# RMS norms: summing the squares over the channels on VectorE and one ones-matmul, in place of eight ones-matmuls

**Profiler page.** One profiled execution on the slowest core, in us unless ns is written; L12 is line 12 of the kernel. 1 busy time (PEld: TensorE's weight loads), 2 busy tenths in 40 slices (PEclk: granted clock), 3 DMA queues, 4 the chain that ended last, 5 costly groups with the idle time before them and its releaser, 6 DMA issues.

```text
span 3368.6 us, 35141 instructions
## 1 busy us (share of the span) xinstructions
PE 3137.5 (93%) x14243; PEld 2090.7 (62%) x14243; DVE 1314.7 (39%) x2070; ACT 737.2 (22%) x1396; POOL 16.6 (0%) x31
## 2 busy tenths in 40 slices
PE   7999999999899999968999978998999997899998
PEld 4888888778554444443433423446888845488886
DVE  2577667446662000140011022223545416164543
ACT  4334344220462010020000012331000025210001
POOL 0000000000000000000000000000000000000000
PEclk8999999999999999969999998999999998999999
DMA  5243444322101222129999961101222210112221
GB/s 212 107 188 132 157 183 181 118 95 75 57 14 50 77 79 84 65 95 420 406 407 414 407 270 50 63 16 59 89 87 85 91 77 26 50 62 89 82 93 50
DMA packets 64221, 451.54 MB, mean 134 GB/s; under 512 B 7264, under 2 KB 7280, under 8 KB 11216
## 3 DMA queue, kind: packets, MB, share of 16 engines
q1 hardware_dynamic: 61200, 439.38, 32.8%
q0 software_dynamic: 2080, 7.04, 0.7%
q10 hardware_dynamic: 800, 3.15, 0.3%
HBM read 445.34 MB, written 2.10 MB: 133 GB/s over the span
## 4 chain that ended last, share of the span: by engine, by line
PE 82%; DMA 6%; DVE 5%; ACT 3%; issue 1%; DVEq 1%; PEld 1%; PEldq 0%; SPq 0%; POOL 0%; ACTq 0%; POOLq 0%
PE PS L223 75%; DMA arena<-stream 3%; DMA ring<-stream 2%; PE PS L1377 1%; PE PS L1487 1%; PEld PS L223 1%; PE PS L1470 1%; DVE arena L1439 1%; DVE stat L1496 1%; ACT hT L318 1%; PE PS L1962 1%; PE PS L1942 1%; DVE stat L2276 0%; PE PS L1945 0%; PE PS L1626 0%
## 5 line engine op out<-in xcount | busy, mean ns | idle before, releaser
L223 PE MATMUL PS<-arena 128*128 128x256 f32 (+4 forms) x4192 | 818.0, 391 | 24.9 <-DMA arena<-stream 11.5
L223 PEld LDWEIGHTS PS<-arena 128*128 128x128 f32 (+1 forms) x4192 | 599.3, 182 | 242.4 <-issue 164.7
L223 PE MATMUL PS<-arena,ring 128*128 128x256 f32 (+1 forms) x2184 | 670.6, 465 | 2.6 <-ACT arena L1411 2.4
L223 PEld LDWEIGHTS PS<-arena,ring 128*128 128x128 f32 x2184 | 414.1, 190 | 242.2 <-issue 205.9
L223 PE MATMUL PS<-hT,ring 128*128 128x256 f32 (+1 forms) x1696 | 532.6, 471 | 28.4 <-ACT hT L318 20.9
L223 PEld LDWEIGHTS PS<-hT,ring 128*128 128x128 f32 x1696 | 326.2, 194 | 223.4 <-issue 185.2
L223 PE MATMUL PS<-ring,arena 128*64 128x512 f32 (+3 forms) x1344 | 254.3, 592 | 22.4 <-ACT arena L1773 8.9
L223 PEld LDWEIGHTS PS<-ring,arena 128*64 128x64 f32 (+2 forms) x1344 | 84.2, 128 | 164.6 <-issue 147.9
L1807 DVE TENSOR_TENSOR arena<-arena,PS 128x512 f32<-128x512 f32 x16 | 11.0, 687 | 414.7 <-PE PS L223 414.7
L223 PE MATMUL PS<-xT,arena 128*128 128x256 f32 x768 | 168.9, 379 | 0.0
L223 PEld LDWEIGHTS PS<-xT,arena 128*128 128x128 f32 x768 | 145.9, 190 | 20.6 <-issue 1.0
(11 more groups left out here) (278 smaller groups left out, 2811.8 us busy)
## 6 DMA issues: line engine op xcount, KB each, us to landing
ring<-stream SPq DMA_DIRECT2D x315, 1024.0 KB, 6.9
arena<-stream SPq DMA_DIRECT2D x96, 1024.0 KB, 9.6
arena<-stream SPq DMA_DIRECT2D x8, 512.0 KB, 4.9
arena<-x ACTq DMA_DIRECT2D x1, 2048.0 KB, 9.9
xT<-stream SPq DMA_DIRECT2D x2, 1024.0 KB, 15.7
arena<-arena POOLq DMA_DIRECT2D x16, 128.0 KB, 2.6
arena<-x POOLq DMA_DIRECT2D x2, 1024.0 KB, 6.8
out<-arena SPq DMA_DIRECT2D x4, 512.0 KB, 2.7
```

The costliest lines, as they stand in the source:

```text
L223: ins = nc.tensor.matmul(out_, lhsT, rhs, start=start, stop=stop_, **kw)
```

**Starting point.**

| what | value |
|---|---|
| measured time, median of 3 | 3367.57 us |
| profiled execution: own time / span | 3370.42 / 3368.6 us |
| granted TensorE clock, mean | 0.971 |
| TensorE matmul (PE) busy | 3137.5 us, 93% |
| VectorE (DVE) busy | 1314.7 us, 39% |
| ScalarE (ACT) busy | 737.2 us, 22% |
| chain that ended last | PE 82%, DMA 6%, DVE 5%, ACT 3% |

**Computes.**

```python
def rmsnorm(x, g):
    xf = x.astype(jnp.float32)
    y = xf * lax.rsqrt(jnp.mean(xf * xf, axis=-1, keepdims=True) + EPS)
    return (y * g).astype(x.dtype)

def modulate(h, g, shift, scale):
    return rmsnorm(h, g) * (1 + scale) + shift
...
    h = modulate(x, g, shift, scale)         # norms 0, 1, 2, 4, 7, 8, 9
    x = rmsnorm(x, final_norm_g)             # norm 3, end of the first block
    cq, ckv = rmsnorm(h @ w_dq, g_q), rmsnorm((h @ w_dkv)[..., :256], g_kv)   # norms 5, 6
    return rmsnorm_2(x, g_final)             # norm 10
```

**Patch.** VectorE adds blocks 1 to 7 of the squares to block 0, each as soon as its square is there, with a drain between the adds; then it signals a new semaphore, and TensorE multiplies the one summed block by the ones. All eleven norms are changed in this way. What else differs is the argument that hands the squares' tile to the function.

```diff
         def norm_pe(pe, use, sq, kt=KT, n=T):
-            for k in range(kt):
-                pe.wait_ge(n_sq, NSQ[use] + k + 1)
-                mm(PS[:, 7, 0:n], ones, sq[:, k, 0:n], k == 0, k == kt - 1, n_ss if k == kt - 1 else None)
+            pe.wait_ge(n_ac, use + 1)
+            mm(PS[:, 7, 0:n], ones, sq[:, 0, 0:n], True, True, n_ss)
...
-        def norm_dve(v, use, src, dst, g=None, kt=KT, n=T):
-
+        def norm_dve(v, use, src, dst, sq, g=None, kt=KT, n=T):
+
+            for k in range(1, kt):
+                v.wait_ge(n_sq, NSQ[use] + k + 1)
+                v.drain()
+                ins = nc.vector.tensor_tensor(sq[:, 0, 0:n], sq[:, 0, 0:n], sq[:, k, 0:n], ALU.add)
+            ins.then_inc(n_ac, 1)
             v.wait_ge(n_r, use + 1)
             v.drain()
             for k in range(kt):
...
-            norm_dve(v, 8, xT, hT)
+            norm_dve(v, 8, xT, hT, hT)
```

More of the change, by code:

```diff
@@ L198, in build @@
         mods_ok = sem("mods_ok")
-        n_sq, n_ss, n_r, n_h, n_mod = (sem(n) for n in ("n_sq", "n_ss", "n_r", "n_h", "n_mod"))
+        n_sq, n_ac, n_ss, n_r, n_h, n_mod = (sem(n) for n in ("n_sq", "n_ac", "n_ss", "n_r", "n_h", "n_mod"))
         x_ok = sem("x_ok")
@@ L473, in start_dve @@
             v.drain().then_inc(cs_ok, 1)
-            norm_dve(v, 0, x0, hT)
-            norm_dve(v, 1, cT, HC, n=TC)
+            norm_dve(v, 0, x0, hT, hT)
+            norm_dve(v, 1, cT, HC, HC, n=TC)
             v.wait_ge(ada_sel, ADA0 + 1)
@@ L1926, in mla_dve @@
         def mla_dve(v):
-            norm_dve(v, 5, cq, cq, lambda k: V[:, V_GQ + k:V_GQ + k + 1], kt=QT)
-            norm_dve(v, 6, ckv, ckv, lambda k: V[:, V_GKV + k:V_GKV + k + 1], kt=KVT)
+            norm_dve(v, 5, cq, cq, sqb, lambda k: V[:, V_GQ + k:V_GQ + k + 1], kt=QT)
+            norm_dve(v, 6, ckv, ckv, sqb, lambda k: V[:, V_GKV + k:V_GKV + k + 1], kt=KVT)
             v.wait_ge(t_cs, 1)
@@ L2311, in end_dve @@
         def end_dve(v):
-            norm_dve(v, 10, xT, xf, lambda k: V[:, V_GF + k:V_GF + k + 1])
+            norm_dve(v, 10, xT, xf, hT, lambda k: V[:, V_GF + k:V_GF + k + 1])
         block = ctx.enter_context(nc.Block())
@@ L2448, in _ @@
             residual_dve(v, G_OUT, 24, lambda j: mod[:, 16 + j:17 + j], fresh=True)
-            norm_dve(v, 2, xT, hT)
+            norm_dve(v, 2, xT, hT, hT)
             route_dve(v)
             experts_dve(v)
-            norm_dve(v, 3, xT, xT, lambda k: V[:, V_FN + k:V_FN + k + 1])
-            norm_dve(v, 4, xT, hT)
+            norm_dve(v, 3, xT, xT, hT, lambda k: V[:, V_FN + k:V_FN + k + 1])
+            norm_dve(v, 4, xT, hT, hT)
             angles_dve(v)
@@ L2457, in _ @@
             residual_dve(v, G_MWO, 32, lambda j: mod2[:, 16 + j:17 + j])
-            norm_dve(v, 7, xT, hT)
+            norm_dve(v, 7, xT, hT, hT)
             ff_dve(v, 0, 7)
-            norm_dve(v, 8, xT, hT)
+            norm_dve(v, 8, xT, hT, hT)
             swa_qkv_dve(v)
@@ L2463, in _ @@
             residual_dve(v, G_SWO, 40, lambda j: mod2[:, 64 + j:65 + j])
-            norm_dve(v, 9, xT, hT)
+            norm_dve(v, 9, xT, hT, hT)
             ff_dve(v, 1, 9)
```

**Effect.** The kernel needs nearly the same time, 0.26% more.

The changed kernel takes 3375.42 us (median of 7 runs, 3373.63 to 3382.29) against 3367.57 us: ratio 1.0026, 95% interval 1.0014 to 1.0038. The change costs about 8 us.

The account below looks back on a forecast made before the run. TensorE was taken to bound the kernel as a whole, with its sum the slow link inside a norm. Norm stretches of about -3.6 us and clock losses of about +8 gave net +4.4; forecast 3371.5 us, range 3362 to 3380.

Parts of the forecast that it names:

- Its sum, +4.4 us: Whole kernel: norm stretches about -3.6 us against clock losses of about +8 behind norms; net 0.13% slower.
- its faster end: Whole kernel: clock losses already there or hidden behind VectorE's weight sums or DMA; 3362 us, chance of faster 0.11.
- its own -3.6 us: All norm stretches: warm norms +1.5, norm 1 +2.5, the other counted norms -7.6 us.
- The norms' own stretches: First square to Ln in full-size norms: two squares, seven adds, handover, one matmul; 7.6 us warm or 8.45 cold.
- 6.1: Norms 2 to 10: warm 2, 8, 10 lose +1.5 us in all; 3, 4, 7, 9 and two short ones gain, -7.6.
- The first stage: Norm 1: its adds queue behind norm 0's eight multiplies on VectorE, +2.5 us.
- The clock behind the norms: Stages behind norms 2, 4, 5, 6 and 8: without matmuls as warm-up, 1 to 3 us lost each, about +8.

**Why the prediction was right in its number and wrong in its reasons.**

The forecast was 3371.5 us (3362 to 3380), a small loss; measured are 3375.42 us, ratio 1.0026 (1.0014 to 1.0038). (Its sum, +4.4 us, gives 3372.0 us; and its faster end, with the shorter norms alone, would be 3364.0 by its own -3.6 us and not 3362.) The main cause is norms 0 and 1, at the start of the kernel: with these two alone summed on VectorE the kernel took 3378.47 us, ratio 1.0026 (1.0014 to 1.0037), and with all but norm 1 summed, and TensorE's program filled up with one-column matmuls to its old length, 3369.76 us, ratio 0.9999 (0.9990 to 1.0008). Norm 1's adds wait behind norm 0's multiplies on VectorE, which makes norm 1 4.73 us longer (in the kernel with one-column fillers in both norms, norm 1 put back to its eight matmuls took 3373.76 us to 3369.76), and the shorter program of TensorE moves its code loads onto weight loads that the recurrence waits for, about 4 us. The other nine norms make no difference that can be measured: 0.9997 for six of them, 1.0007 for three, each interval with 1 in it.

- **The norms' own stretches: right, a little low.** The forecast worked out 7.6 or 8.45 us from seven adds and one matmul, and said that norms with TensorE warm lose and the others gain. Measured are 8.75 to 8.78 us in each full-size norm: adds at 0.77 in place of 0.75 us, a cold matmul of 2.07 in place of 1.9. Before, norms 2, 8 and 10 took 7.91 us and norms 3, 4, 7 and 9 took 9.6 to 10.4, so the signs came as forecast; norms 2 to 10 together gave 3.4 us where the forecast had 6.1. Which norms are warm is not fixed, though: with their eight matmuls kept, norm 10 took 9.57 us in another kernel and norm 9 7.91.
- **The first stage: seen, but mis-sized.** The forecast said that norm 1's adds queue behind norm 0's eight multiplies on VectorE, and gave +2.5 us; a gain of norm 0 stands nowhere in its sum. Norm 1 went from 5.26 to 9.99 us, +4.73; norm 0 gave 2.12 back. The sum also ended at the norm: TensorE idled 10 us, and the gemm behind took 3.64 for 1.92 us at half clock. From norm 0's first square to the first recurrence gemm the four kernels with norms 0 and 1 summed took 40.6 to 44.6 us, the three with both norms' eight matmuls 37.5 to 38.3. So the stage lost 3.0 us in the trace of the whole change, near the +2.5, and up to 7.0 in another. Of that spread 1.6 us is a group of 16 matmul records just ahead of the recurrence, which took 1.94 us at full clock with the whole change and 3.57 at half clock in the trace before and in the longest one.
- **The recurrence behind it: not in the sum at all.** It lost about 4 us more (1373.3 to 1374.2 against 1369.3 to 1370.2 us), though nothing in it was changed. The matmuls taken out of norms 0 and 1 shorten TensorE's program, so its loads of code come at other times, and now fall on weight loads that the heads wait for: 8.4 in place of 6.9 us for one load, 1.0 to 1.5 us of waiting each time. With one-column matmuls as fillers in the two norms the stretch fell to 1371.05 us. About 1 us of it stays; there the waits for the same loads are 1.4 us longer in all.
- **The clock behind the norms: wrong.** The forecast took 8 us for the stages behind norms 2, 4, 5, 6 and 8, which would start cold since the eight matmuls no longer warm TensorE up. From a norm's Ln to the next norm's first square, the stages behind norms 2, 4, 5 and 6 took 562.0, 51.7, 3.6 and 201.8 us before and 559.2, 51.2, 3.6 and 202.3 after. Behind norm 2 there was nothing to lose, as the granted clock over its first 16 us was at 0.54 already before (0.50 after). The loss behind norm 8 is there in the trace (222.4 to 225.7 us), but it came as well in a kernel whose norm 8 kept its eight matmuls (225.95 us, 0.78 granted in the first 13.7 us of the gemm), and in one with extra matmuls there (226.8). In another with the eight it did not come (222.38 us, 1.00 granted). The step that failed is "without the matmuls as a warm-up, the stages behind lose 1 to 3 us each, about +8 in all": the five stages together are 0.5 us longer in the trace after, and from norm 2 to the end every kernel took 1933 to 1937 us, the one before among the longest. What sets the clock behind norm 8 stays open.

So that the number came out near is luck: 8 us for cold starts, of which the two traces hold 0.5, stood in for 4.3 us of the recurrence that were not in the sum and for 2.7 us that the later norms did not give.

The Trainium skill, Runtime: NRT & Kernel Launch, section "Instruction fetch mechanics", says that an engine's program is fetched by DMA in blocks of 16 KiB, 256 instructions, and that the cost of crossing a block is mostly hidden. The trace agrees on the block: packets of 16 KB, about 250 TensorE records apart. It disagrees on the cost where a fetch meets a load that the engines wait for: VectorE waited 1.4 us more for the third head's weights.

**What to carry to other kernels.**

Before work is moved to an idle engine, look at what that engine does in the same place in program order, not at its share of the span: VectorE was 39% busy, and busy just where norm 1 needed it. A helper that is used eleven times is eleven changes; time them in groups, as the loss can sit in two of them. And a difference of 3 us at one place of one profile, such as a warm or a cold start, has to be seen in a second kernel before it is given to the code.

**What the runs showed of the hardware that was not expected.**

- Code loads, 16 KB each, slow a weight load that they meet late: of two 1 MB units issued together, the second lands about 6.9 us behind its issue without one, and after 8.15 to 8.41 us where a code load starts 5.4 to 6.3 us behind the issue. With one in the first 0.8 us it took 7.0 to 7.6. Taking instructions out of one stage moves where the code loads fall in later stages, which cost about 4 us in a stretch whose own code is unchanged.
- The granted clock at the same place can differ with the same work ahead: after 3.26 us of idle time, behind eight matmuls, the gemm behind norm 8 started at 1.2 GHz in one kernel and at 2.4 GHz in two others, worth 3.6 us. In the five kernels with norm 8 summed on VectorE it started at 1.2 GHz each time. What decides it was not found.
